# Token tiles routed one at a time between the pooling tiles and in attention's tail, with other PSUM banks, other homes for the biases and later loads of QKV weights

## The diff under test

- In layer 0 the pooling tiles are interleaved with norm, transposition, router, choice and entries of earlier tiles on each engine; `choose(3)` and `put(3)` come ahead of the splits of the first expert and of the first shared tile. In layer 1 the last tile's projection, norm and transposition move into `dense`, between entries.
- GpSimd's norms, row stores and table entries become one order (`route`, `put_entries`). The pooled rows get a place of their own in the raw buffer (they shared one with the ordered rows), so the first expert's matrices are loaded after the last pooling product.
- Transposed rows of the dense part go to PSUM banks 2 and 3, its hidden products to banks 0 and 1.
- In the first and last steps of the expert loop the gather takes its indices from the list itself and the copy of them follows it.
- QKV's biases go to raw words that the weights have left, and are loaded after two weight tails in place of after the last norm; QKV's weight chunks 0 to 3 are loaded after all scatter-adds of layer 0.

```diff
--- before.py
+++ after.py
@@ -221,7 +221,7 @@
     pool_w = at(raw, 9728, len(WINDOWS), 2, GROUP_CH)
-    pooled = [at(work, 1888, CHUNKS, P), at(work, 640, CHUNKS, P)]
+    pooled = [at(raw, 6144 + b * D, CHUNKS, P) for b in range(2)]
@@ -232,8 +232,8 @@
     q_nat = at(raw, 8192, TILES, D)
-    bqkv = at(parf, 0, QKV)
-    rope = at(parf, QKV, TILES, 2, HEAD // 2)
+    bqkv = at(raw, 6144, QKV)
+    rope = at(raw, 3584, TILES, 2, HEAD // 2)
     bo = par[:, 2, :]
@@ -261,10 +261,11 @@
     ps_list = psum[:, 4, :]
-    ps_h_dense = [psum[:, 2, :], psum[:, 0, :]]
+    ps_xT_dense = psum[:, 2:4, :]
+    ps_h_dense = [psum[:, 0, :], psum[:, 1, :]]
     ps_y = psum[:, 5:7, :]
     ps_prev = psum[:, 7, :]
-    ps_log = [psum[:, 7, 0:EXPERTS], psum[:, 5, 0:EXPERTS]]
+    ps_log = psum[:, 7, 0:EXPERTS]
@@ -499,12 +500,11 @@
             shared_matrix(0, u)
-        for piece in range(PIECES):
-            expert_matrix(0, 0, 0, 3, piece)
-        sp.wait_ge(s_norm, 1 * TILES)
-        for u in (1, 2):
+        sp.wait_ge(s_mix, TILES)
+        for u in range(3):
             for piece in range(PIECES):
                 expert_matrix(0, 0, u, 3 + u, piece)
+        sp.wait_ge(s_norm, 1 * TILES)
         load_par([(par[:, 0, :], bc(i["ln_gain"][0, 1])), (par[:, 1, :], bc(i["ln_bias"][0, 1]))])
@@ -512,11 +512,14 @@
                 sp.wait_ge(once["split_over"], 1)
+                for b in range(2):
+                    sp.wait_ge(s_scat[0][b], 16 * (EXPERTS // 2))
             sp.dma_start(wqkv_raw[:, k, :], i["attn_wqkv"][0, k * P:(k + 1) * P, :]).then_inc(s_wqkv[k], 16)
-        sp.wait_ge(s_norm, 2 * TILES)
-        load_par([(bqkv, bc(i["attn_bqkv"][0])), (rope, c["rope"]), (bo, bc(i["attn_bo"][0])),
-                  (negsink, bc(i["attn_sinks"][0]))])
+        load_par([(bo, bc(i["attn_bo"][0])), (negsink, bc(i["attn_sinks"][0]))])
+        sp.wait_ge(s_qtail, 2)
+        load_par([(bqkv, bc(i["attn_bqkv"][0]))])
         sp.wait_ge(s_qtail, CHUNKS)
+        load_par([(rope, c["rope"])])
         sp.dma_start(band_raw, c["band"]).then_inc(s_band, 16)
@@ -565,18 +568,29 @@
-        def norms_and_rows(l):
-
+        def route(l):
+
+            n = 2 * l * TILES
             if l == 0:
                 order_matrices(l)
-            for t in range(TILES):
-                if l and t == TILES - 1:
-                    order_matrices(l)
-                    store_rows(l, 0)
-                    store_rows(l, 1)
-                rstd(2 * l * TILES + t)
-            for t in range(2 * l, TILES):
-                store_rows(l, t)
+                for t in range(TILES - 1):
+                    rstd(n + t)
+                    store_rows(l, t)
+            else:
+                for t in range(TILES - 1):
+                    rstd(n + t)
+                order_matrices(l)
+                for t in range(TILES - 1):
+                    store_rows(l, t)
+            pool.wait_ge(S[l]["blank"], 16)
+            put_entries(l, 0, 0, 2)
+            rstd(n + TILES - 1)
+            put_entries(l, 0, 2, TOP_K)
+            put_entries(l, 1, 0, 2)
+            store_rows(l, TILES - 1)
+            put_entries(l, 1, 2, TOP_K)
+            put_entries(l, 2, 0, TOP_K)
+            put_entries(l, 3, 0, TOP_K)
@@ -592,16 +606,14 @@
-        def fill_table(l):
+        def put_entries(l, t, first, end):
             places = table[l].rearrange("r (e k) -> (r e) k", k=2)
-            pool.wait_ge(S[l]["blank"], 16)
-            for t in range(TILES):
-                pool.wait_ge(S[l]["entry"], t + 1)
-                for k in range(TOP_K):
-                    pool.indirect_dma_start(
-                        places, bass.IndirectOffsetOnAxis(ap=entry_at[:, t, k:k + 1].bitcast(U32), axis=0),
-                        entry[:, t, k, :], None).then_inc(S[l]["table"], 16)
+            pool.wait_ge(S[l]["entry"], t + 1)
+            for k in range(first, end):
+                pool.indirect_dma_start(
+                    places, bass.IndirectOffsetOnAxis(ap=entry_at[:, t, k:k + 1].bitcast(U32), axis=0),
+                    entry[:, t, k, :], None).then_inc(S[l]["table"], 16)
...
@@ -621,13 +639,17 @@
                     hold_waits()
+                    tokens = (lists[0:CAP, n.expert, 0:1] if direct else index[0:CAP, n.ring(8):n.ring(8) + 1])
                     pool.indirect_dma_start(
                         xg[n.ring(4)][0:CAP, :], None, rows[:, :],
-                        bass.IndirectOffsetOnAxis(ap=index[0:CAP, n.ring(8):n.ring(8) + 1].bitcast(U32), axis=0),
+                        bass.IndirectOffsetOnAxis(ap=tokens.bitcast(U32), axis=0),
                         bounds_check=SEQ - 1, oob_is_err=False).then_inc(s_xg[l][n.ring(4)], 16)
+                    if direct:
+                        copy_index()
                 if valid(-2):
...
                     pool.wait_ge(s["yout"], n.times(1, 1))
+                    pool.wait_ge(s["index"], n.times(1, 1 - 4))
                     if not n.at(0):
...
@@ -1130,36 +1151,63 @@
             if l == 0:
+                pool_tile(0)
+                norm_apply(0)
+                router_tail(0)
+                pool_tile(1)
+                norm_apply(1)
+                tile_tail(0)
+                pool_tile(2)
+                norm_apply(2)
+                choose(l, 0)
                 tile_tail(1)
-                choose(l, 0)
-            else:
+                dve.wait_ge(s_const, 32)
+                entry_tokens()
                 put(l, 0)
-            tile_tail(2)
-            if l == 0:
-                put(l, 0)
-            choose(l, 1)
-            tile_tail(3)
-            put(l, 1)
-            if l == 0:
+                pool_tile(3)
+                choose(l, 1)
+                norm_apply(3)
+                tile_tail(2)
+                put(l, 1)
                 shared_tails(0, 0)
                 shared_tails(0, 1)
-            shared_tails(l, 2)
-            choose(l, 2)
-            tile_hidden(0)
-            put(l, 2)
-            tile_hidden_tail(0)
-            choose(l, 3)
-            tile_hidden(1)
+                choose(l, 2)
+                tile_tail(3)
+                put(l, 2)
+                tile_hidden(0)
+                choose(l, 3)
+                shared_tails(0, 2)
+                tile_hidden_tail(0)
+                put(l, 3)
+                tile_hidden(1)
+            else:
+                tile_tail(1)
+                put(l, 0)
+                projection_out(3)
+                dve.wait_ge(s_wo_used, TILES)
+                norm_stats(3)
+                tile_tail(2)
+                choose(l, 1)
+                norm_apply(3)
+                put(l, 1)
+                tile_hidden(0)
+                choose(l, 2)
+                tile_tail(3)
+                shared_tails(l, 2)
+                put(l, 2)
+                choose(l, 3)
+                tile_hidden_tail(0)
+                put(l, 3)
+                tile_hidden(1)
+            most_chosen(l)
             first_expert(l, 0)
...
             shared_tile(l, 0)
-            put(l, 3)
-            most_chosen(l)
             tile_hidden(2)
...
             tile_hidden_tail(2)
+            shared_tile(l, 1)
             tile_hidden(3)
-            shared_tile(l, 1)
             tile_hidden_tail(3)
...
@@ -1430,33 +1475,50 @@
-            rows_transposed(l, 1)
             if l == 0:
-                router(l, 0)
+                rank(0)
+                router(l, 1)
+                rows_transposed(l, 2)
+                rank(1)
+                router(l, 2)
+                rows_transposed(l, 3)
+                first(0)
+                rank(2)
+                router(l, 3)
+                hidden_transposed(0)
+                first(1)
+                rank(3)
+                second(0)
+                hidden_transposed(1)
+                first(2)
+                second(1)
+                hidden_transposed(2)
+                first(3)
+                second(2)
+                hidden_transposed(3)
+                second(3)
             else:
                 rank(0)
-            rows_transposed(l, 2)
-            router(l, 1)
-            if l == 0:
-                rank(0)
-            rows_transposed(l, 3)
-            router(l, 2)
-            rank(1)
-            first(0)
-            router(l, 3)
-            rank(2)
-            first(1)
-            hidden_transposed(0)
-            first(2)
-            second(0)
-            rank(3)
-            hidden_transposed(1)
-            first(3)
-            hidden_transposed(2)
-            second(1)
-            hidden_transposed(3)
-            second(2)
-            second(3)
+                router(l, 1)
+                rows_transposed(l, 2)
+                first(0)
+                rank(1)
+                router(l, 2)
+                first(1)
+                rows_transposed(l, 3)
+                first(2)
+                rank(2)
+                router(l, 3)
+                hidden_transposed(0)
```

(119 more changed lines are left out.)

3 lines of the change are left out of this document (removed).

## What the kernel has to compute

```python
for i in range(DEPTH):                      # 2 layers
    mix = _pool_mixer(...) if i == 0 else _swa_attention(...)
    x = _layer_norm(ALPHA * x + mix, ln_gain[i, 0], ln_bias[i, 0])
    ff = _moe(x, w_router[i], b_router[i], w1[i], w3[i], w2[i], ws1[i], ws3[i], ws2[i])
    x = _layer_norm(ALPHA * x + ff, ln_gain[i, 1], ln_bias[i, 1])

def _moe(x2, ...):
    scores = sigmoid(x2 @ w_router)
    sel = scores + b_router                 # best 4 of 8 groups, then top 8 experts
    gate = chosen scores / their sum * 2.5
    routed = sum over chosen e of gate_e * (silu(x2 @ w1[e]) * (x2 @ w3[e])) @ w2[e]
    shared = (silu(x2 @ ws1) * (x2 @ ws3)) @ ws2
    return routed + shared
```

## The kernel as it stood

| what | value |
|---|---|
| median of 3 runs | 1833.08 us (1829.64 to 1835.0) |
| the profiled execution's own time, and its span | 1835.13 us, 1833.3 us |
| TensorE matmul, busy share | 87% |
| VectorE, busy share | 76% |
| ScalarE, busy share | 65% |
| GpSimd, busy share | 29% |
| bytes moved, mean rate | 514.03 MB, 280 GB/s |
| mean granted TensorE clock | 0.936 |

### Profiler output for the unedited kernel

The page is one execution under the profiler, slowest core; times in us unless marked ns, Lnnn a source line. Parts: engine busy times, 40 slices in busy tenths (PEclk is TensorE's granted clock), DMA queues, the critical chain, the costliest instruction groups (busy, mean ns, idle before and its releaser), DMA issues. The chain is left out here.

```text
span 1833.3 us, 25671 instructions
## 1 busy us (share of the span) xinstructions
PE 1595.4 (87%) x7836; PEld 1174.0 (64%) x7836; DVE 1401.7 (76%) x1944; ACT 1190.1 (65%) x1552; POOL 532.4 (29%) x505
## 2 busy tenths in 40 slices
PE   6759999899989989948889895999999999999991
PEld 6746666666666666626778784666666666666661
DVE  5667988888888888855467676788988887888883
ACT  3326877787778777840244433688888877878780
POOL 1442333232333233111000044333332332323222
PEclk9689999999999999979879988999999999999996
DMA  6558999999999999952030154899999999999983
GB/s 243 174 178 257 362 363 368 363 369 354 356 348 352 352 352 347 304 201 69 24 104 1 33 206 160 268 372 364 369 373 367 360 364 348 357 353 363 349 262 108
DMA packets 154833, 514.03 MB, mean 280 GB/s; under 512 B 28960, under 2 KB 30560, under 8 KB 154720
## 3 DMA queue, kind: packets, MB, share of 16 engines
q1 hardware_dynamic: 121728, 437.42, 64.2%
q0 software_dynamic: 33024, 75.63, 17.0%
HBM read 485.60 MB, written 61.47 MB: 298 GB/s over the span
## 5 line engine op out<-in xcount | busy, mean ns | idle before, releaser
L948 DVE TENSOR_TENSOR split<-raw,split 128x1024 fp32r<-128x1024 f32 x780 | 920.4, 1221 | 82.4 <-ACT split L676 78.0
L1342 PE MATMUL psum<-split,xT 128*96 128x512 f32 (+1 forms) x3696 | 914.1, 404 | 30.3 <-DVE split L948 13.2
L676 ACT ACTIVATE split<-raw 128x1024 fp32r<-128x1024 f32 x780 | 786.3, 1054 | 144.4 <-DMA raw<-in_expert_w 130.0
L1342 PEld LDWEIGHTS psum<-split,xT 128*96 128x96 f32 (+1 forms) x3696 | 620.4, 171 | 275.3 <-issue 21.2
L635 POOL DMA_INDIRECT sums<-xn,work x128 | 189.0, 1476 | 792.3 <-ACT xn L796 663.0
L1342 PE MATMUL psum<-split,hT 128*96 128x512 f32 (+1 forms) x1584 | 386.6, 392 | 5.8 <-DVE hT L969 3.3
L1342 PEld LDWEIGHTS psum<-split,hT 128*96 128x96 f32 (+1 forms) x1584 | 256.4, 162 | 113.7 <-DVE hT L969 3.6
L959 DVE TENSOR_TENSOR xT<-psum,xT 128x384 fp32r<-128x384 f32 (+1 forms) x280 | 146.3, 564 | 98.5 <-ACT xT L681 98.2
L796 ACT ACTIVATE xn<-psum,work 96x1024 f32<-96x1024 f32 x128 | 141.9, 1108 | 100.1 <-PE psum L1342 99.5
L681 ACT ACTIVATE xT<-psum 128x768 fp32r<-128x768 f32 (+1 forms) x140 | 115.6, 826 | 131.4 <-PE psum L1348 130.6
L612 POOL COPY work<-work 96x1 int32 (+1 forms) x128 | 145.9, 1140 | 12.9 <-DMA work<-table 12.9
(11 more groups left out here) (141 smaller groups left out, 993.6 us busy)
## 6 DMA issues: line engine op xcount, KB each, us to landing
raw<-in_expert_w SPq DMA_DIRECT2D x768, 512.0 KB, 11.8
raw<-in_shared_w SPq DMA_DIRECT2D x12, 512.0 KB, 11.7
raw<-in_attn_wqkv SPq DMA_DIRECT2D x8, 768.0 KB, 7.8
rows<-work POOLq DMA_DIRECT2D x8, 512.0 KB, 6.5
sums<-xn SPq DMA_DIRECT2D x8, 512.0 KB, 7.1
xn<-sums POOLq DMA_DIRECT2D x8, 512.0 KB, 5.2
raw<-in_attn_wo SPq DMA_DIRECT2D x8, 512.0 KB, 4.4
xn<-in_x SPq DMA_DIRECT2D x4, 512.0 KB, 10.1
```

Source lines behind the costliest of these rows:

```text
L676: act.activation(split_slot(slot)[:, 0, cols], raw_slot(slot)[:, cols], ACT.Copy).then_inc(S[l]["head"], 1)
L948: dve.tensor_tensor(w[:, 1, cols], raw_slot(slot)[:, cols], w[:, 0, cols].bitcast(F32), ALU.subtract).then_inc(S[l]["tail"], 1)
L1342: mm = pe.matmul(out_ap, stationary(a), moving(b), start=first and k == 0, stop=last and k == len(PASSES) - 1)
```

## Measured

Faster: a run takes 1.2% less time than it did.

The changed kernel took 1811.43 us (median of 4 runs, 1806.23 to 1815.07), the kernel before 1832.99 us (median of 4, 1829.64 to 1835.0) beside it: a ratio of 0.9881, 95% interval 0.986 to 0.9902, so 21.6 us less. The profiled execution took 1813.72 us with a span of 1811.9 us.

A forecast was written before the change was run, and what follows sets the result against it. It took DMA and TensorE together to bound the unchanged expert loops, so only their starts and the turn count: 1833 - 11 - 8 + 2 - 5 = 1811 us, 1794 to 1828 in 8 of 10 cases.

The forecast's parts named there:

- four terms: The forecast's summands: layer 0 11 us gained, layer 1 8 gained, the turn 2 lost, early QKV biases 5 gained.
- The first routing: Layer 0's routing before its expert loop: lists complete 15 us sooner, but only 11 us counted as gain.
- That gate: Layer 0: shared expert's last addition gates second expert's splits and the weight stream; it should move only 8 to 12 us.
- the place of the last tile's entries: Layer 0: `put(3)` ahead of VectorE's shared work and splits, with entries begun some 12 us earlier, completes lists 15 us sooner.
- Layer 1's routing: Layer 1 before its expert loop: first entry about 5 us sooner, last batch before the splits; 8 us gained.
- The turn between the layers: Before the turn's first norm: two of six weight chunks load only after the last scatter-add, beside returned sums; 2 us lost.
- strongest way to a longer time: Late QKV chunks hold back first norm 12 us, shared expert gates both loops at old times: about 1843 us; slower 0.08.
- The QKV biases: At 860 to 880 us, evicting the first QKV tile waits for late-loaded biases; loading them early gains 5 us.
- The expert loops: Both loops run at the rate of DMA and TensorE together; the change leaves them alone, only their starts move.

## Afterwards

### Why the total was right and its parts were not

The forecast was 1811 us and the measured median is 1811.43. The total and the direction were right, but of its four terms one was four times too large, one half of what it should have been, one came to nothing, and two stretches that it left out moved; that the errors cancelled is luck. The main cause of the measured 21.6 us is the new order of layer 0's routing: with it alone undone the kernel took 1822.3 us, 10.9 us more than the changed one. The second is the early QKV biases: from the first norm to the first softmax it is 94.2 to 95.9 us in the three traces with the old biases and 84.7 to 86.6 in the seven with the early ones. A low clock then took some 5 us back in four of these seven. With the biases and the start of QKV's weight loads alone put back the kernel took 1814.1 us, 2.6 more, which is within the spread of single runs.

- **The first routing, forecast 11 us: the size held, the way to it did not.** The forecast had the lists complete 15 us sooner and the loop held back by the shared expert's last addition, which was to move by 8 to 12 us. That gate is the step that failed: the addition came only 2.1 us sooner (117.86 to 115.73), so by the forecast's own path the term would have been 2 us, and that its 11 us came out is luck. In the trace the last entry was issued 12.2 us sooner, the lists were read 8.1 us sooner, and the first scatter-add came 8.6 us sooner. From the first gather to the first scatter-add all ten traces take 31.8 to 33.7 us, while from the start of the last shared addition it takes 38.4 us before (117.86 to 156.27), 32.0 after (115.73 to 147.69) and 28.6 in a kernel that reads the lists sooner (113.92 to 142.5). So the loop starts with the gather, not with the addition. Nor was it the place of the last tile's entries, which the forecast named first: with them put back behind the splits the kernel took 1806.1 us, not more than the changed one. Which of the other moves within layer 0's order carries the gain was not taken apart.

  What held the read was the landing of the table writes, with 512 KB of shared sums stored beside them: with the read issued ahead of that store it followed the last entry by 2.6 us in place of 5.2, and that entry took 3.6 us to land in place of 6.2. With weight loads alone beside them the writes land late too: in the kernel before, a write at 96.69 us, with two weight loads issued at 96.88 and 98.01 and no store near, took 4.1 us to land, and the write ahead of it 2.1. The Trainium skill, page "DMA: Bandwidth & Descriptors", section "Queues, rings and completion order", says that a DMA's semaphore increment lands only after every earlier write of the same DMA engine, across its queues. The trace agrees in part: in the changed kernel the store issued at 101.06 us landed 6.8 us later, and the table write issued behind it at 101.93 landed at 108.1, after the store; but in the kernel before, a write issued at 110.31, behind the store of 108.31, landed 4.2 us later, ahead of that store, which took 6.8. So whether the small writes wait for the store or only share the DMA engines with it stays open.

- **Layer 1's routing, forecast 8 us: it is worth about 2.** With the old order put back the kernel took 1814.3 us, 2.9 more, and the stretch from the order matrix, which GpSimd makes ahead of the entries, to the first scatter-add was 117.8 us against 115.2; over all traces it is 117.2 to 117.8 us with the old order and 113.9 to 117.1 with the new one. The step that failed took the gain of layer 0 for layer 1. GpSimd issues 32 entries there one after another, about 1.3 us apart (1079.18, 1080.46 below), some 40 us in all; before, it had lost only 0.88 and 4.91 us between two batches waiting for VectorE, so there was little to win except an earlier start. GpSimd's timeline of the kernel before:

```profile
1079.18 0.98 POOL L602 DMA_INDIRECT table<-work  x1 [0.30 <-issue]
1080.46 0.96 POOL L602 DMA_INDIRECT table<-work  x1 [0.30 <-issue]
...
1088.62 1.69 POOL L602 DMA_INDIRECT table<-work  x1 [0.88 <-DVE work L1030]
...
1115.26 0.95 POOL L602 DMA_INDIRECT table<-work  x1 [4.91 <-DVE work L1030]
```

  and of the changed kernel, where the rows of the first entry and of the batches of tiles 1 and 2 show the waits that VectorE still causes:

```profile
1055.50 1.07 POOL L614 DMA_INDIRECT table<-work  x1 [12.18 <-DVE work L1060]
...
1069.87 1.02 POOL L614 DMA_INDIRECT table<-work  x1 [2.34 <-DVE work L1060]
...
1082.36 0.96 POOL L614 DMA_INDIRECT table<-work  x1 [1.94 <-DVE work L1060]
```

  From the order matrix (1049.51 and 1030.01 us) to the first entry it is 28.3 us before and 25.5 after: 2.8 us sooner where 5 were forecast, and nothing was gained behind it.

- **The turn between the layers, forecast 2 us lost: nothing moved.** From the last scatter-add to the first norm it is 14.8 us before and 14.7 after. The forecast saw one effect and left out another that cancels it. The sums are read back 6.6 us after the last scatter-add is issued in place of 11.2 (788.53 - 781.92 against 808.77 - 797.59), as no weights travel beside that scatter-add any more. The first norm then starts 8.1 us after the read is issued in place of 3.7, with four weight loads issued ahead of the sums. With the QKV part alone put back the two are 10.8 and 3.5 us again. GpSimd's rows, before and after:

```profile
797.59 1.41 POOL L635 DMA_INDIRECT sums<-xn,work  x1 [4.28 <-DMA sums<-xn,work]
808.77 2.25 POOL L652 DMA_DIRECT2D xn<-sums  x4 [9.77 <-issue]
```

```profile
781.92 1.42 POOL L657 DMA_INDIRECT sums<-xn,work  x1 [4.46 <-DMA sums<-xn,work]
788.53 2.25 POOL L674 DMA_DIRECT2D xn<-sums  x4 [5.19 <-issue]
```

  The forecast's strongest way to a longer time, a first norm held back by 12 us, did not happen; its 1843 us is also not the sum of its terms, which give 1840 with the biases' 5 us gained.

- **The QKV biases, forecast 5 us: 9.4 us between the two main traces, then some of it lost.** The reading was right. In the kernel before (timeline) the loads were issued after the last norm, VectorE waited 8.62 us for the last of them before it could evict the first tile, and the tail of the third tile's rows, for which TensorE stood idle 7.17 us, came behind that:

```profile
848.32 0.33 SPq L407 DMA_DIRECT2D par<-in_attn_bqkv  x1
...
856.92 0.17 DVE L1220 TENSOR_SCALAR work<-work 128x16 f32<-128x16 f32 x1 [8.62 <-DMA work<-in_attn_sinks]
...
866.01 2.50 PE L1342 MATMUL psum<-split,xT 128*128 128x512 f32 x5 [7.17 <-DVE xT L959]
```

  In the changed kernel the biases are loaded at 789.70 us and the eviction follows VectorE's own work without a wait:

```profile
789.70 0.44 SPq L408 DMA_DIRECT2D raw<-in_attn_bqkv  x1
```

```profile
832.48 0.17 DVE L1267 TENSOR_SCALAR work<-work 128x16 f32<-128x16 f32 x1
832.55 1.28 DVE L1275 TENSOR_TENSOR raw<-psum,raw 128x512 f32<-128x512 f32 x2
```

  The term was too small because behind 7.2 us of idle time TensorE also restarted at the lower clock: 0.51 in 864 to 870 us of the kernel before. The loss came after it: in the changed kernel's trace attention's units, from the first softmax to layer 1's order matrix, took 146.9 us against 141.2. The kernel before with the new QKV loads alone had 141.3 us in one trace and 146.6 in another, with the granted clock at 0.86 and 0.50 in the stretch where they part. Four of the seven traces with the early biases show the long form, none of the three with the old ones; whether the early biases make it more likely is not settled by so few. The Trainium skill, page "TensorE: Matmul & The Clock Gate", section "Part 1: The HAM clock gate", says that "the default state is throttled, and activity releases the throttle". The traces agree only in part: with TensorE busy 18.54 of 20 us the clock stayed at 0.50.

- **The expert loops, forecast unmoved: the first one is 7 us shorter.** From first to last scatter-add it took 641.3 and 639.8 us in two traces of the kernel before and 633.5 to 636.3 us in all eight others. The step that failed is the sentence that the change leaves the loops alone. The first routing isn't the reason, for with the old one and only the QKV part new it took 633.5 and 634.6 us, and 634.7 with all but the first routing new. The QKV part isn't needed either: with it undone the loop took 636.3 us. It is long only in the kernel that has none of the changes. No instruction of the loop's steady body was meant to differ between the kernel before and the one with the QKV part alone. The difference doesn't come from the loop's start, where the gathers changed, and most of it not from its end, where the loads of QKV's weights changed: from the first scatter-add up to the 17th scatter-add the kernel before took 159.3 and 159.4 us and the others 157.7 to 160.1, up to the 49th 491.0 and 491.2 against 485.6 to 489.6. A slow chip does not explain it, for on each of the four chips on record the kernel before took 1831.2 to 1834.4 us. Why the loop is longer in the kernel before stays open; what the three undone parts leave of the measured gain, 21.6 - 10.9 - 2.9 - 2.6 = 5.2 us, is of that size, though each of these medians is uncertain by some us, and the moved PSUM banks and the gather that reads the list itself were undone in no run.

### What to carry to other kernels

When an order of work is changed so that a chain of small writes ends sooner, look at what large transfer was issued just ahead of the read that waits for them: the small writes may land late beside it. Here the order of two DMA issues moved the read by 2.6 us against the last write, about as much as the new order of layer 1 was worth. Price a reordered stage by the idle time that its busiest serial engine has inside it, not by the gain of a sister stage. A total that comes out right is no proof of its terms: cut both traces at the same marks and compare stretch by stretch.

### What the runs showed of the hardware that was not expected

- A wait on small writes of one queue grew with transfers on another: the lists were read 5.2 us after the last entry was done with a 512 KB store issued 0.9 us ahead of that entry, 2.6 us with the store behind the read, and 1.2 us in the kernel before, where the store was issued at 108.31 us and the last entry at 114.10. Beside weight loads alone one such write took 4.1 us to land, the write ahead of it 2.1.
- One kernel, traced twice, ran the same 20 us of attention at a granted clock of 0.86 and of 0.50, with TensorE busy 17.43 and 18.54 us of them; it cost 5.3 us.
- Two kernels whose first expert loop has the same steps took 641.3 and 639.8 us for it in the one, 633.5 and 634.6 us in the other.
